# RWKV levels: the transposed inverse formed on the other two quarters of the array and carried back across partitions by VectorE

**Trace summary.** How to read it: one execution, slowest core, us unless ns; L and a number is a source line. 1 busy time by engine, 2 the same in 40 slices (tenths; PEclk the granted TensorE clock), 3 DMA queues, 4 the chain that set the end, 5 groups by cost and what they waited for, 6 DMA issues and landing times.

```text
span 1531.7 us, 20047 instructions
## 1 busy us (share of the span) xinstructions
PE 1130.3 (74%) x8586; PEld 660.0 (43%) x8586; DVE 366.9 (24%) x969; ACT 205.3 (13%) x469; POOL 61.6 (4%) x178
## 2 busy tenths in 40 slices
PE   6899997999997566566565568988855655656656
PEld 5787886888644122122221216765412212212211
DVE  1254677564324010010100101232201001001001
ACT  2124122333112000000000001243000000000000
POOL 6000002231000000000000000000000000000000
PEclk9899998999998778787787888998878878887877
DMA  6642421001288999999999998412799999999996
GB/s 150 194 144 76 125 69 56 3 3 58 110 319 336 428 428 427 428 427 428 427 427 429 427 400 319 165 56 110 324 427 428 428 426 429 426 429 427 427 427 257
DMA packets 88195, 452.77 MB, mean 296 GB/s; under 512 B 18301, under 2 KB 50215, under 8 KB 66599
## 3 DMA queue, kind: packets, MB, share of 16 engines
q1 hardware_dynamic: 88103, 451.44, 72.7%
HBM read 450.37 MB, written 1.05 MB: 295 GB/s over the span
## 4 chain that ended last, share of the span: by engine, by line
PE 48%; DMA 42%; SPq 5%; DVE 3%; ACT 1%; issue 1%; DVEq 1%; ACTq 0%
DMA arena<-in_moe_w_gate 15%; DMA arena<-in_moe_w_down 14%; DMA arena<-in_moe_w_up 11%; PE ps L1131 8%; PE ps L660 7%; PE ps L697 5%; PE ps L820 4%; PE ps L1165 4%; PE ps L1142 2%; PE ps L810 2%; SPq L319 2%; SPq L396 1%; PE ps L900 1%; PE ps L920 1%; PE ps L924 1%
## 5 line engine op out<-in xcount | busy, mean ns | idle before, releaser
L1131 PE MATMUL ps<-arena 128*32 128x512 f32 x1792 | 255.3, 734 | 247.8 <-DMA arena<-in_moe_w_gate 148.7
L1131 PEld LDWEIGHTS ps<-arena 128*32 128x32 f32 x1792 | 70.4, 132 | 431.6 <-issue 431.6
L1165 PE MATMUL ps<-arena 128*32 128x512 f32 x896 | 127.2, 731 | 85.1 <-DMA arena<-in_moe_w_down 85.1
L2064 DVE TENSOR_TENSOR arena<-arena,ps 128x512 f32<-128x512 f32 x16 | 11.0, 688 | 517.8 <-PE ps L1131 508.0
L660 PE MATMUL ps<-arena 128*128 128x256 f32 x576 | 130.1, 389 | 2.7 <-DVE arena L1564 1.6
L660 PEld LDWEIGHTS ps<-arena 128*128 128x128 f32 x576 | 112.5, 196 | 19.9 <-DVE arena L1564 2.2
L1165 PEld LDWEIGHTS ps<-arena 128*32 128x32 f32 x896 | 35.1, 131 | 167.8 <-issue 167.8
L697 PE MATMUL ps<-arena 128*128 128x256 f32 x416 | 95.1, 386 | 0.7 <-ACT arena L1362 0.7
L697 PEld LDWEIGHTS ps<-arena 128*128 128x128 f32 x416 | 79.9, 194 | 14.6 <-issue 2.7
L2069 DVE COPY arena<-ps 128x512 f32<-128x512 f32 x16 | 11.1, 692 | 242.1 <-PE ps L1165 213.8
L1056 PEld LDWEIGHTS ps<-arena 128*128 128x128 f32 x512 | 61.7, 201 | 15.5 <-issue 15.5
(11 more groups left out here) (353 smaller groups left out, 1218.6 us busy)
## 6 DMA issues: line engine op xcount, KB each, us to landing
arena<-in_moe_w_gate SPq DMA_DIRECT2D x64, 2048.0 KB, 21.9
arena<-in_moe_w_up SPq DMA_DIRECT2D x64, 2048.0 KB, 20.9
arena<-in_moe_w_down SPq DMA_DIRECT2D x64, 2048.0 KB, 20.5
arena<-in_e_w_in SPq DMA_DIRECT2D x25, 1024.0 KB, 5.4
arena<-in_e_w_out SPq DMA_DIRECT2D x4, 2048.0 KB, 8.3
arena<-in_o_w_in SPq DMA_DIRECT2D x6, 1024.0 KB, 12.1
arena<-in_o_w_out SPq DMA_DIRECT2D x2, 2048.0 KB, 10.0
h<-in_x SPq DMA_DIRECT2D x1, 1024.0 KB, 5.1
```

Of the source, the lines that this page charges most:

```text
L1131: strips_together(kind, block, lambda q, k, half, w, start, stop: pe.matmul(ps[32 * q:32 * q + 32, 4 + kind, :], xg[:, k, q * SLOTS:(q + 1 ...
L1165: strips_together(2, block, lambda q, k, half, w, start, stop: pe.matmul(ps[32 * q:32 * q + 32, 6 + half, :], hidT[:, k, q * SLOTS:(q + 1) ...
```

**Starting point.**

| | before |
|---|---|
| time, median of 3 runs | 1527.65 us (1526.35 to 1530.13) |
| the profiled execution, its own time | 1533.41 us |
| its span | 1531.7 us |
| granted TensorE clock, mean | 0.867 |
| PE busy | 1130.3 us (74%) |
| DVE busy | 366.9 us (24%) |
| ACT busy | 205.3 us (13%) |
| DMA, share of 16 engines | 72.7% |
| stretch 322 to 352 us (one pair): PE, DVE, ACT busy | 29.80, 18.03, 11.57 us |
| the same stretch: granted clock, DMA share | 1.00, 0.01 |

**Task.**

```python
def step(s, inp):
    r_t, w_t, k_t, v_t, a_t, b_t = inp
    sa = jnp.einsum("bhvk,bhk->bhv", s, a_t)
    s = s * w_t[:, :, None, :] + sa[..., None] * b_t[:, :, None, :] + v_t[..., None] * k_t[:, :, None, :]
    return s, jnp.einsum("bhvk,bhk->bhv", s, r_t)
```

**Modification.** The transposed products of line 924 go to the quarters off the diagonal: the operands stay in their partitions q, the result lands in the other half of the partitions, in the upper half of bank 4w+1, whose lower half holds `L X`. They are issued in turn with the first products, one and one. VectorE takes X in one copy of 128 partitions as before, and XT in two copies of 64 partitions, each from the other half of the bank's partitions. The semaphore x_level counts 32 steps a pair instead of 22; `L X` of the next level, and the first products of the last step, wait for all three copies of their w, and the later waits for the XT copy are dropped.

```diff
@@ Pool
-                    pool.wait_ge(S("x_level"), pair * 22 + 18 + 2 * w + 2)
+                    pool.wait_ge(S("x_level"), pair * 32 + 26 + 3 * w + 3)
@@ TensorE, levels
                         if n == 0:
-                            pe.wait_ge(S("x_level"), pair * 22 + w + 1)
+                            pe.wait_ge(S("x_level"), pair * 32 + w + 1)
                         else:
-                            pe.wait_ge(S("x_level"), pair * 22 + 2 + 4 * (n - 1) + 2 * w + 1)
+                            pe.wait_ge(S("x_level"), pair * 32 + 2 + 6 * (n - 1) + 3 * w + 3)
...
                         pe.wait_ge(S("lx_taken"), pair * 12 + 2 * n + w + 1)
-                        if n:
-                            pe.wait_ge(S("x_level"), pair * 22 + 2 + 4 * (n - 1) + 2 * w + 2)
-                        elif pair:
+                        if n == 0 and pair:
                             pe.wait_ge(S("solved"), 2 * (pair - 1) + w + 1)
                         for m in range(4):
-                            for q in halfs:
+                            for q, other in (halfs, halfs[::-1]):
                                 pe.matmul(ps[q, 4 * w + 2, m * HD:(m + 1) * HD], xt[q, m, :], TX[w][q, m, :],
                                           start=True, stop=True, skip_group_check=True)
-                        for m in range(4):
-                            for q in halfs:
-                                i = pe.matmul(ps[q, 4 * w + 2, (4 + m) * HD:(5 + m) * HD], TX[w][q, m, :], xt[q, m, :],
-                                              start=True, stop=True, skip_group_check=True)
+                                i = pe.matmul(ps[other, 4 * w + 1, (4 + m) * HD:(5 + m) * HD], TX[w][q, m, :],
+                                              xt[q, m, :], start=True, stop=True, skip_group_check=True)
                         i.then_inc(S("xlx"), 1)
@@ TensorE, last_level
-                    pe.wait_ge(S("x_level"), pair * 22 + 18 + 2 * w + 1)
+                    pe.wait_ge(S("x_level"), pair * 32 + 26 + 3 * w + 3)
...
-                    pe.wait_ge(S("x_level"), pair * 22 + 18 + 2 * w + 2)
                     pe.wait_ge(S("lx_taken"), pair * 12 + 10 + w + 1)
@@ VectorE, take_level
-                for side, dst in enumerate((X[w], XT[2 * (pair % 2) + w])):
+                both, halfs = slice(0, P), (slice(0, HD), slice(HD, P))
+                for dst, side, bank, to, of in ((X[w], 0, 2, both, both),
+                                                (XT[2 * (pair % 2) + w], 1, 1, halfs[0], halfs[1]),
+                                                (XT[2 * (pair % 2) + w], 1, 1, halfs[1], halfs[0])):
                     dve.copy_predicated(
-                        dst.rearrange("p m (b r t) -> p m b r t", r=2, t=2 << n)[:, :, :, side, :],
-                        bc(half_blocks(halves[:, 5 * side + n, :], n, side).bitcast(I32).unsqueeze(1), 4, blocks,
+                        dst[to].rearrange("p m (b r t) -> p m b r t", r=2, t=2 << n)[:, :, :, side, :],
+                        bc(half_blocks(halves[of, 5 * side + n, :], n, side).bitcast(I32).unsqueeze(1), 4, blocks,
                            2 << n),
-                        ps[:, 4 * w + 2, side * 4 * HD:(side + 1) * 4 * HD].rearrange(
+                        ps[of, 4 * w + bank, side * 4 * HD:(side + 1) * 4 * HD].rearrange(
                             "p (m b r t) -> p m b r t", m=4, r=2, t=2 << n)[:, :, :, side]
                         ).then_inc(S("x_level"), 1)
```

**After the run.** The edit cost 0.85% of the run time.

| | before | after |
|---|---|---|
| time, median of 4 runs each | 1527.35 us (1526.35 to 1530.13) | 1541.87 us (1536.88 to 1543.17) |
| ratio | 1 | 1.0085 (95%: 1.0064 to 1.0106) |
| the profiled execution, its own time | 1533.41 us | 1543.17 us |
| its span | 1531.7 us | 1541.4 us |
| PE busy | 1130.3 us | 1120.0 us |

A forecast was written before the change was run, and what follows sets the result against it. It took TensorE's chain of products in the levels as the bound, with DMA nearly idle. A loss of 4.1 us a pair, 16.4 in four, plus a little for reordering made 17 us: 1545 us, range 1531 to 1563.

The forecast's parts named there:

- where, and that it counts whole: Five doubling levels of each of four RWKV pairs: TensorE sets the time, DMA nearly idle, so any change reaches the end whole.
- the main cause: VectorE's copies in the levels: three for two, about 1.0 us against 0.50, and the next products wait for all three.
- I predicted 2.7 us: Levels 1 to 3 and last step, w0's products' end to w1's next products' end: about 2.7 us against 2.02.
- I had 1.3 us over the 2.16 of before: Level 0 of each pair, whose copy takes 0.45 us: predicted to lose 1.3 us.
- I had 4.1: Predicted loss for one pair over its levels and last step: 4.1 us, 16.4 us in four pairs.
- where I had 0.7: Predicted loss for each of levels 1 to 3 and the last step: 0.7 us more.
- I count no gain: Transposed products on the other two quarters: pace looks like weight loading by area, 0.029 us a record, so no gain.
- The strongest way to a faster kernel: Quarters side by side and copies overlapping at 0.2 us: 20 levels 0.27 us shorter each, 1522 us; faster given 6%.

**Why the prediction was right in its time and wrong in two of its terms.**

**What it said.** It gave 1545 us, 17 us lost, and 1541.87 us was measured, 14.5 us lost. That agreement is in part luck: two terms were put at nothing, a gain of 8.5 us and a loss of about 5, and they partly cancel.

**Right: where, and that it counts whole.** The change acts where TensorE's products follow one another without a gap and the DMA engines idle, so the stage's loss should reach the end whole. The stage grew by 13.5 us, from 130.6 to 144.2 us, the kernel by 14.5 us. It holds in both directions: with four quarters and two copies the stage was 13.2 us shorter and the kernel 12.7, with two quarters and three copies the stage was 22.1 us longer and the kernel 22.8.

**Right: the main cause.** The loss comes from VectorE. XT now takes two copies of 64 partitions in place of one of 128; the three copies of one w take about 0.96 us instead of 0.50, because none overlaps the one before, and the next `L X` waits for all three. I predicted 2.7 us from the end of w0's products to the end of w1's next `L X`, and it was 2.66 us, against 2.02 us before. For level 0 I had 1.3 us over the 2.16 of before, 3.5 us, and at full clock it was 3.54 us, of which six copies in a row take 2.79, 0.465 us each. On two quarters, with the same three copies and waits, the kernel's ratio was 1.0147 and a pair took 4.4 us more at full clock; I had 4.1. Step by step it was 1.44 us more for level 0, where I had 1.3, and 0.71 to 0.73 for the next three, where I had 0.7. With the crossing copies replaced by one copy of 128 partitions, and all else of the change kept, the ratio was 0.9916, 12.7 us faster than before. The main cause is shown by this run and the change: the same products on four quarters, 30.3 us a pair with two copies, 35.4 us with three. In one of the five steps VectorE's other work, 1.40 us between two levels' copies, also stands in the row and adds 0.2 us a pair; I had no term for it.

**Wrong: "I count no gain" for the four quarters.** I took the 0.029 us a record for weight loading by area, from a 128 x 128 weight that needs four times as long, and so expected the same pace on four quarters. The records came at 0.0145 us each: twice the pace. The one ratio of 4 had more than one reading, and I had rows of nothing but two quarters on the diagonal. With two copies the four quarters give 34.45 - 30.26 = 4.2 us a pair, about 17 us in four; with three copies 37.55 - 35.42 = 2.1 us a pair, 8.5 us in all, since w1's products hide behind the copies. Half of the gain is lost that way. The Trainium skill, "TensorEngine Tiling (Array Packing)", section "Key Properties", says that different tiles of the array can load weights and multiply in parallel. The trace agrees: 0.0145 against 0.029 us a record. Its section "PSUM Bottleneck" warns that after a fourfold speedup by tiling the copies out of PSUM may become the bottleneck. Here it was so at twice the pace, with three copies that don't overlap: w1's products end about 1.4 us before the six copies do.

**Missing: the clock.** TensorE now waits for VectorE in every level, and in the trace of the change its granted clock fell to 0.50, its 1.2 GHz level, for about 3.5 us right behind such a wait, and again in pairs 3 and 4. I had no term for that. Against a run at full clock with the same copies and extra products in TensorE's gaps, pairs 2 to 4 took 1.5, 1.5 and 3.0 us more, 6.1 us of the stage's loss; before the change the only low clock of the stage was in pair 1, where it cost 1.3 us. The extra products kept the clock at 1.00 in pairs 2 to 4 of their trace. In the medians this is less certain: that kernel took 1537.50 us against 1541.87, but its ratio was 1.0076 (1.0061 to 1.0091). That the gaps cause the drops isn't shown: with two quarters and two copies TensorE was busy for 33.6 of 34.5 us a pair, and its last pair fell to 0.90 as well. The Trainium skill, "TensorE: Matmul & The Clock Gate", Part 1, says that the throttled state is the default and activity releases it. The trace of the change agrees at the stage's start: with TensorE idle from 255 to 257 us the granted clock was 0.50, and it rose between 261 and 262 us, with TensorE at work.

**The sum.** From pair 1 to the end of pair 4: copies and waits on two quarters +4.4 us a pair, four quarters -2.1, so 2.2 us a pair; pair 4, at full clock in the run with filled gaps, 2.0 us; 8.7 us in four. The clock adds 6.1 us, less 1.3 us that the kernel before lost to a low clock in pair 1 of its own trace. That is 13.5 us, and 13.5 were measured. The terms are differences of one trace each, so that they add up says little by itself. The forecast had 4.1 a pair, nothing for the quarters and nothing for the clock.

**The strongest way to a faster kernel** that I named, 5 us less, needed both that the four quarters run side by side and that the three copies overlap at 0.2 us each. The first was true. The second was not: copies alternating between the halves of the partitions came at 0.32 us.

**The wait by itself.** On two quarters with two copies, letting `L X` wait for both copies and taking XT from the other bank in turn took a ratio of 1.0036: 1.25 us a pair, 5.8 us in the medians. With the next products waiting only for X's copy in two of the five steps, the change's ratio fell from 1.0085 to 1.0041. So the wait is a real part of the cost, and not the most of it.

**What to carry to other kernels.**

Work taken off the engine that sets the pace is worth only what the next engine leaves: count the row of instructions between two products on both engines, and compare it with the products that it must hide behind. Half of the gain of four quarters was hidden behind copies here, and the third copy cost more than all of it: 5.2 us a pair (30.26 to 35.42) against 4.2. When a result lands in other partitions, price the copies one by one, with their start partitions in order, from a row of the trace where copies alternate in the same way.

**What the runs showed of the hardware.**

- Four 64 x 64 quarters of the array, each with its own weights and 64 moving columns of float32, take a new record every 0.0145 us; two quarters on the diagonal take one every 0.029 us.
- A VectorE copy that starts on other partitions than the one before doesn't overlap it: 0.32 us from start to start for 128 elements a partition, against 0.48 us for two that start on the same partition. This holds whether the copy crosses the partitions or not; with straight half copies only the first of the two overlapped. The Trainium skill, "VectorE: DVE Perf Modes", section "Two Vector instructions with no wait between them", has the rule: an instruction whose input or output starts in another quadrant (32 partitions) than the last one's starts only when all earlier ones have finished. The traces agree: 1.90 us for six copies of which none may overlap, and 1.66 us for six of which two may.
- A half copy costs as much as a whole one: 0.29 us for 64 partitions and for 128, with 128 elements a partition.
- TensorE's granted clock fell to 0.50 in a stage where it was busy for 30.1 of 35.4 us, and stayed at 1.00 in pairs 2 to 4 where filled gaps had it busy for 33.1 of 35.5 us. The kernel with two quarters and three copies was busy for 34.7 of 37.6 us in its second and third pair and kept 1.00 too. But pair 1 of the change and pairs 1 to 3 with three straight copies kept 1.00 at about 30.2 us of 34 to 35.4, and the kernel with two quarters and two copies, busy for 33.6 of 34.5 us, fell to 0.90 in its last pair. What decides it isn't shown.
